# Norms behind both feed-forward stages summed with a token per partition, the first four tiles of V as one group, and the output turned before it is normalised

## The edit

The squares of both norms behind the feed-forward stages are summed by matmuls whose stationary side is the block of squares and whose moving side is one column of ones, so that a sum stands in the partition of its token, as 128x4 for a half of the tokens. Root and reciprocal act on these few columns. Behind the first stage the result is spread back over all partitions by four transposes of a broadcast column. Behind the second, the scaled blocks are turned first, and the reciprocal then multiplies each row as a scalar, in the same instruction that adds the shift. GpSimd adds only the first four blocks of each half; the other four are added by TensorE. V's tiles 0 to 3 walk the feature blocks together in four banks. The sample tokens' matmuls take 512 columns instead of twice 256. Squares, late residual updates and the splits of V's weights are reordered around it; the state rows' copies move from VectorE to ScalarE.

```diff
@@ -106,9 +106,9 @@
-TAIL_SQUARES = ([(0, k, False) for k in range(4)] + [(1, k, False) for k in range(4)]
-                + [(0, 4, False), (0, 6, False), (1, 5, False), (1, 7, False), (0, 5, False), (0, 7, True),
-                   (1, 4, False), (1, 6, True)])
+TAIL_SQUARES = ([(c, k, False) for k in range(KH) for c in range(2)]
+                + [(0, 4, True), (0, 6, True), (1, 5, True), (1, 7, True), (0, 5, True), (0, 7, True),
+                   (1, 4, True), (1, 6, True)])
...
+    STAT = (6, 7, 6)
+    STAT_COLS = (slice(0, 4), slice(0, 4), slice(16, 17))
+    NORM_COLS = (slice(0, 4), slice(4, 8), slice(8, 9))
+    YBANK = (0, 3, 1, 4, 2, 5)
...
+            def scaled(c, k):
+                wait_residual(3, c, k)
+                blk_ = x2[:, k, c * PH:(c + 1) * PH]
+                nc.scalar.activation(blk_, blk_, ACT.Identity, scale=prompt_scalar(SCALEF, k)).then_inc(y_scaled, 1)
             def root(i, c):
                 act.wait_ge(sumsq_mm, i * 3 + c + 1)
+                if i % 2 == 1:
+                    nc.scalar.activation(nstd[:, NORM_COLS[c]], bank[STAT[c]][:, STAT_COLS[c]], ACT.Sqrt,
+                                         scale=1.0 / D, bias=epst[:, 0:1]).then_inc(std_ready, 1)
+                    return
                 b = ((6, 7, 5), (2, 5, 6), (6, 7, 6), (2, 5, 6))[i][c]
...
             def tail_of(f):
                 i = 2 * f + 1
-                squares(i, 8, 12)
...
+                if f == 1:
+                    squares(i, 10, 12)
+                    scaled(1, 0)
+                    scaled(1, 1)
+                    squares(i, 12, 14)
+                    for k in range(KH, KT):
+                        scaled(0, k)
+                    root(i, 0)
+                    scaled(1, 2)
+                    scaled(1, 3)
+                    squares(i, 14, 16)
+                    squares_of_samples(i)
+                    root(i, 1)
+                    for k in range(KH, KT):
+                        scaled(1, k)
+                    for b in range(2):
+                        act.wait_ge(rows_turned, 3 + b)
+                        nc.scalar.activation(tailrow[:, b * HALF:(b + 1) * HALF], bank[(2, 5)[b]][0:TAIL, :], ACT.Copy)\
+                          .then_inc(tail_ready, 1)
+                    root(i, 2)
+                    for b in range(2):
+                        act.wait_ge(y_turned, 8 + b + 1)
+                        nc.scalar.activation(yrow[:, NT - 1, b * HALF:(b + 1) * HALF], bank[YBANK[(8 + b) % 6]][:, :],
+                                             ACT.Copy).then_inc(yrow_act, 1)
+                    return
+                v_split(0, E_K1[1])
+                squares(i, 10, 14)
                 root(i, 0)
+                v_split(1, E_P4[1])
+                act.wait_ge(ffn_mm, done(f, ALL - 1, EVENTS))
+                for k in range(KT):
+                    normalised(0, k)
+                    if k == 1:
+                        squares(i, 14, 15)
+                    elif k == 2:
+                        v_split(2, E_K1[1])
+                    elif k == 3:
+                        squares(i, 15, 16)
+                    elif k == 4:
+                        root(i, 1)
+                    elif k == 5:
+                        v_split(3, E_P4[1])
+                    elif k == 6:
+                        squares_of_samples(i)
+                for k in range(KT):
+                    normalised(1, k)
+                    if k == 1:
+                        root(i, 2)
+                act.wait_ge(xs_step, 6)
+                nc.scalar.activation(xn_hi[:, :, SEQ:TOK], n_sqs[1][:, :, :], ACT.Copy).then_inc(xn_hi_ready, 1)
+                v_split(4, E_P7[1])
+                v_split(5, E_P3[1])
...
             def reciprocal(i, c):
                 dve.wait_ge(std_ready, i * 3 + c + 1)
+                if i % 2 == 1:
+                    nc.vector.reciprocal(nrst[:, NORM_COLS[c]], nstd[:, NORM_COLS[c]]).then_inc(rstd_ready, 1)
+                    return
...
@@ -1967,63 +2049,90 @@
                 else:
                     scale_gain(SCALEF)
                 dve.wait_ge(mod_step, (5, 6)[f])
-                for rho in range(DOWN):
+                for rho in range(DOWN - 1):
                     down(rho)
...
+                if f == 1:
+                    late_snap0()
+                    out_rows(0, 0)
+                    late_z1()
+                    out_rows(0, 1)
+                    late_snap1()
+                    sample_update(1)
+                    for t in range(1, 3):
+                        for b in range(2):
+                            out_rows(t, b)
+                    reciprocal(i, 1)
+                    reciprocal(i, 2)
+                    for b in range(2):
+                        out_rows(3, b)
+                    samples_modulated(i, x2[:, :, SEQ:TOK], tmp, tmp)
+                    for t in range(4, NT - 1):
+                        for b in range(2):
+                            out_rows(t, b)
+                    return
+                for k in range(KT + 1):
+                    normalised(0, k)
+                    if k == 1:
+                        late_snap0()
+                    elif k == 2:
+                        v_split(1, E_P4[1])
+                    elif k == 3:
+                        late_z1()
+                        late_snap1()
+                    elif k == 4:
+                        v_split(2, E_P7[1])
+                        sample_update(1)
+                    elif k == 5:
+                        reciprocal(i, 1)
+                    elif k == 6:
+                        v_split(3, E_P3[1])
+                for k in range(KT + 1):
+                    normalised(1, k)
+                    if k == 3:
...
+            def normalised(c, k):
+                n = c * KT + k
+                cols = slice(c * PH, (c + 1) * PH)
+                if k < KT:
+                    if k == 0:
+                        dve.wait_ge(rstd_spread, c + 1)
+                    if n >= 2:
+                        dve.wait_ge(xn_lo_ready, n - 1)
+                    nc.vector.scalar_tensor_tensor(tbuf[:, k % 2, :], x2[:, k, cols], prompt_scalar(SCALEM, k),
+                                                   bank[STAT[c]][:, :], ALU.mult, ALU.mult).then_inc(t_ready, 1)
+                if k > 0:
+                    dve.wait_ge(xn_hi_ready, n)
+                    nc.vector.scalar_tensor_tensor(xn_lo[:, k - 1, cols], tbuf[:, (k - 1) % 2, :],
+                                                   prompt_scalar(SHIFTM, k - 1),
+                                                   xn_hi[:, k - 1, cols].bitcast(F32), ALU.add, ALU.subtract)\
+                      .then_inc(xn_lo_ready, 1)
+            def out_rows(t, b):
+                m = 2 * t + b if t < 4 else 2 * t + b + 2
+                if t % 4 == 0 and b == 0:
+                    dve.wait_ge(rstd_ready, 9 + t // 4 + 1)
+                    dve.wait_ge(shift_copied, 2)
+                dve.wait_ge(y_turned, m + 1)
+                cols = slice(b * HALF, (b + 1) * HALF)
+                nc.vector.scalar_tensor_tensor(yrow[:, t, cols], bank[YBANK[m % 6]][:, :], nrst[:, t:t + 1],
+                                               shift_rows[:, cols], ALU.mult, ALU.add).then_inc(yrow_dve, 1)
...
+            def row_sums(i, c, srcs, opens, ends):
+                cols = STAT_COLS[c]
+                for n, src in enumerate(srcs):
+                    for b in range(cols.stop - cols.start):
+                        last = nc.tensor.matmul(bank[STAT[c]][:, cols.start + b:cols.start + b + 1],
+                                                src[:, b * P:(b + 1) * P], ones[:, 0:1],
+                                                start=opens and n == 0 and b == 0,
+                                                stop=ends and n == len(srcs) - 1, skip_group_check=True)
+                if ends:
+                    last.then_inc(sumsq_mm, 1)
+            def early_sums(i, c):
+                if c == 1:
+                    pe.wait_ge(xs_written, i + 1)
+                else:
+                    pe.wait_ge(xs_written, i)
+                pe.wait_ge(acc_added, added(i, 8))
+                pe.wait_ge(squared, i * NSQ + (10, 12)[c])
+                row_sums(i, c, [acc[i][:, c, :], tsq[(8, 10)[c]], tsq[(9, 11)[c]]], True, False)
+            def late_sums(i, c):
+                pe.wait_ge(squared, i * NSQ + (14, 16)[c])
+                row_sums(i, c, [tsq[(12, 14)[c]], tsq[(13, 15)[c]]], False, True)
+            def sample_sums(i):
+                pe.wait_ge(squared_s, i + 1)
+                if i == 1:
+                    pe.wait_ge(t_ready, KT)
+                else:
+                    pe.wait_ge(std_ready, 3 * i + 1)
+                row_sums(i, 2, [sqs[i][:, k, :] for k in range(KT)], True, True)
+            def spread(i, c):
+                pe.wait_ge(rstd_ready, 3 * i + c + 1)
+                for b in range(4 if c < 2 else 1):
```

(212 more changed lines are left out.)

158 lines of the change are left out of this document (46 added, 112 removed).

## The computation

```python
def _rms(x, g):
    return x * lax.rsqrt(jnp.mean(x * x, axis=-1, keepdims=True) + EPS) * g
def _modulate(xn, shift, scale):
    return xn * (1.0 + scale[:, None, :]) + shift[:, None, :]
def _swiglu(x, w_gate, w_up, w_down):
    return (silu(x @ w_gate) * (x @ w_up)) @ w_down

x = x + 0.5 * g1 * _swiglu(mod(rms(x)), ...)      # feed-forward 1, D_FF 2816
x = x + gm * mixer(mod(rms(x)))                    # z = xn @ w_in; V is one slice of z
x = x + 0.5 * g2 * _swiglu(mod(rms(x)), ...)      # feed-forward 2
y = mod(rms(x))                                    # final norm, then y is stored
```

## The kernel as it stood

| what | value |
|---|---|
| time, median of 3 | 2582.8 us |
| profiled execution | 2580.92 us, span 2579.2 us |
| TensorE matmul busy | 2426.5 us, 94% |
| VectorE busy | 1688.2 us, 65% |
| ScalarE busy | 1058.8 us, 41% |
| GpSimd busy | 202.4 us, 8% |
| sample tokens' matmuls of 256 columns (L2391, L2393, L2395) | 1584 |
| one block of 128x512 in the first norm, VectorE (L2008, L2014) | 0.75 + 0.67 us |
| mean granted TensorE clock | 0.974 |
| last matmul of the first stage's down projection starts | 904.93 us |
| last matmul of the second stage's down projection starts | 2532.74 us |

### Profiler output for the unedited kernel

The page is one execution under the profiler, slowest core; times in us unless marked ns, Lnnn a source line. Parts: engine busy times, 40 slices in busy tenths (PEclk is TensorE's granted clock), DMA queues, the critical chain, the costliest instruction groups (busy, mean ns, idle before and its releaser), DMA issues.

```text
span 2579.2 us, 33343 instructions
## 1 busy us (share of the span) xinstructions
PE 2426.5 (94%) x12144; PEld 2065.1 (80%) x12144; DVE 1688.2 (65%) x2635; ACT 1058.8 (41%) x1818; POOL 202.4 (8%) x223
## 2 busy tenths in 40 slices
PE   7899999999999969999999998978999999989995
PEld 3578777787788747999999998967788788878884
DVE  4967666766566774666666666159666767666666
ACT  3544444444333442443334434125444444433334
POOL 3000000100000110010011110110000000000002
PEclk9999999999999989999999999988999999999998
DMA  9245544556865432312222223122554543496531
GB/s 360 75 144 168 184 151 151 173 172 219 316 224 210 161 102 73 130 47 61 61 61 61 61 61 134 44 106 80 180 162 149 177 149 115 166 339 257 220 131 76
DMA packets 245125, 381.11 MB, mean 148 GB/s; under 512 B 16641, under 2 KB 158137, under 8 KB 243462
## 3 DMA queue, kind: packets, MB, share of 16 engines
q1 hardware_dynamic: 232302, 345.15, 38.6%
q0 software_dynamic: 10240, 33.56, 4.6%
q10 hardware_dynamic: 2456, 0.75, 0.1%
HBM read 262.93 MB, written 116.47 MB: 147 GB/s over the span
## 4 chain that ended last, share of the span: by engine, by line
PE 69%; DVE 16%; DMA 5%; issue 4%; ACT 3%; POOL 1%; SPq 1%; DVEq 0%; ACTq 0%; POOLq 0%
PE bank L466 20%; PE bank L467 20%; PE bank L468 20%; DMA h_dram<-stage_lo 3%; DVE u_lo L543 3%; PE bank L2395 2%; PE bank L2393 2%; PE bank L2391 2%; POOL acc L968 1%; DVE stage_lo L1717 1%; DVE wraw L570 1%; DVE ada_lo L1732 1%; PE bank L2411 1%; DVE h L1725 1%; PE bank L2413 1%
## 5 line engine op out<-in xcount | busy, mean ns | idle before, releaser
L466 PE MATMUL bank<-ops,u_hi 128*128 128x512 f32 x1232 | 489.0, 397 | 22.9 <-ACT g L1142 12.1
L543 DVE TENSOR_TENSOR u_lo<-wraw,u_hi 128x512 fp32r<-128x512 f32 (+2 forms) x532 | 318.8, 616 | 291.1 <-ACT u_hi L537 289.7
L467 PE MATMUL bank<-ops,u_hi 128*128 128x512 f32 x1232 | 485.5, 394 | 0.0
L468 PE MATMUL bank<-ops,u_lo 128*128 128x512 f32 x1232 | 483.3, 392 | 0.0
L466 PE MATMUL bank<-xn_hi,w_hi 128*128 128x384 f32 x1152 | 388.1, 337 | 15.7 <-DVE xn_lo L2230 9.7
L537 ACT ACTIVATE u_hi<-wraw 128x512 fp32r<-128x512 f32 (+2 forms) x532 | 291.5, 567 | 248.8 <-PE bank L468 181.5
L467 PE MATMUL bank<-xn_lo,w_hi 128*128 128x384 f32 x1152 | 385.9, 335 | 0.0
L468 PE MATMUL bank<-xn_hi,w_lo 128*128 128x384 f32 x1152 | 385.8, 335 | 0.0
L466 PEld LDWEIGHTS bank<-ops,u_hi 128*128 128x128 f32 x1232 | 234.7, 191 | 85.2 <-ACT g L1142 13.3
L468 PEld LDWEIGHTS bank<-ops,u_lo 128*128 128x128 f32 x1232 | 234.0, 190 | 50.5
L467 PEld LDWEIGHTS bank<-ops,u_hi 128*128 128x128 f32 x1232 | 234.8, 191 | 47.4
(11 more groups left out here) (287 smaller groups left out, 4419.2 us busy)
## 6 DMA issues: line engine op xcount, KB each, us to landing
h_dram<-stage_hi SPq DMA_DIRECT2D x154, 256.0 KB, 2.4
h_dram<-stage_lo SPq DMA_DIRECT2D x154, 256.0 KB, 2.7
ada_raw<-in_w_ada POOLq DMA_DIRECT2D x96, 256.0 KB, 3.3
raw<-in_w_in SPq DMA_DIRECT2D x48, 512.0 KB, 4.7
wraw<-in_w_ffn_gate SPq DMA_DIRECT2D x44, 512.0 KB, 3.9
wraw<-in_w_ffn_up SPq DMA_DIRECT2D x44, 512.0 KB, 5.0
wraw<-in_w_ffn_down SPq DMA_DIRECT2D x48, 384.0 KB, 4.3
x<-x_dram SPq DMA_DIRECT2D x6, 2304.0 KB, 11.8
```

Of the source, the lines that this page charges most:

```text
L466: nc.tensor.matmul(out, hi, mov_hi, start=first, stop=False, skip_group_check=True)
L467: nc.tensor.matmul(out, hi, mov_lo, start=False, stop=False, skip_group_check=True)
L468: return nc.tensor.matmul(out, lo, mov_hi, start=False, stop=last, skip_group_check=True)
L543: nc.vector.tensor_tensor(unit(u_lo, u, n), unit_source(u, n), unit(u_hi, u, n).bitcast(F32), ALU.subtract).then_inc(u_lo_ready, 1)
```

## Forecast, written ahead of the run

TensorE was taken to bound both feed-forward stages and V, standing idle while a norm runs between them. The terms summed as 2582.8 - 24 - 19 - 5.5 + 2 = 2536 us, range 2524 to 2549 us.

## Measured

Run time stayed within half a per cent, down by 0.29%.

The changed kernel takes 2574.73 us (median of 17 runs, 2567.73 to 2583.53) against 2582.54 us of the kernel before: a ratio of 0.9971, 95% interval 0.9963 to 0.9979. It is faster, by 7.8 us and not by 47. The page after gives a span of 2572.9 us, TensorE busy 2435.5 us (95%), GpSimd 182.6 us where it was 202.4, and a mean granted clock of 0.973 where it was 0.974 (the share of its full speed that TensorE was granted).

What follows compares the result with a forecast made beforehand.

Steps and rivals of the forecast that it cites:

- sums, root, reciprocal, spread and first block: Norm behind the first stage, before V: small sums through first normalised block were put at 6 us together.
- the extra sums: Added TensorE work: turning the shift and these additional sums were to cost about 2 us.
- V's early start: Behind the first stage: V, effectively starting 36 us behind it, would need only 12 us of that, minus 24 us.
- The end: Behind the second stage: last matmul to last row copy would fall from 40 us to 21 us, minus 19 us.
- The sample matmuls: Sample tokens' matmuls with 512 columns instead of twice 256: 792 pairs times 0.007 us, minus 5.5 us.
- The strongest way to the other side: Samples wait for four weight units, weight splits held back: 38 rounds lose 1.5 us each, 57 us, 2593 us; slower 0.02.

## Afterwards

### Why the prediction was wrong

**What was measured.** The change was predicted to take 2582.8 us to 2536 us (2524 to 2549); it took 2574.73 us, a gain of 7.8 us, ratio 0.9971 (0.9963 to 0.9979).

**The main cause.** The sums that replaced GpSimd's additions and the wide reciprocals are many small matmuls on TensorE, the engine that already sets the time. Each sum of 128 tokens is a float32 matmul with a 128x128 stationary block and one moving column; the trace shows it as two matmuls with two weight loads, 0.105 us each at the full clock (16 in 1.68 us) and 0.20 us at half (24 in 4.91 us). They take 13.0 us of the path at the first norm and 16.15 us at the second. With four of five blocks left out of the prompt's sums at the first norm alone the kernel took 2560.6 us, at the second alone 2565.7 us: 14.2 and 9.1 us less than the changed kernel. With all sums kept but the four late blocks of squares of each half in fp32r (the type of the big matmuls' operands), for which each sum needs one pass instead of two, it took 2559.3 us, 15.4 us less than the changed kernel.

**The step of the prediction that failed.** It put sums, root, reciprocal, spread and first block at 6 us and "the extra sums" with the turned shift at 2 us. Those two terms should have held 29.2 us for the sums alone. The trace of before has no sum of one column, but it has the samples' eight float32 sums of 128 columns in the first norm:

```profile
918.98 2.06 PE L2330 MATMUL bank<-sqs,ones 128*128 128x128 f32 x16 [0.58 <-ACT sqs L1074]
```

That is two records for each sum, 0.13 us each. The number of matmuls in the diff (40 sums per norm for the prompt, 8 for the samples) times two such steps is an estimate of 2 x 48 x 2 x 0.13 = 25 us. The Trainium skill, "TensorE: Matmul & The Clock Gate", section "LDWEIGHTS (loading the stationary operand)", gives the time of a weight load in ns as its columns over 1.2, which for 128 columns is an estimate of 107 ns. The trace of the changed kernel agrees by the step of the sums at the full clock, 0.105 us; at half clock the step is 0.20 us.

**V's early start.** The prediction said that V could start soon behind the stage on half the tokens. That was right: its first matmul comes 3.3 us behind the stage's last, before 26 us. But the prediction missed that V's first six tiles fill the six banks and that the first eviction stands behind the whole norm in ScalarE's order: 9.0 us pass before the seventh tile starts. With the samples' root, reciprocal and spread moved ahead it is 3.6 us and the kernel took 2567.1 us, 7.6 us less; runs of the two kernels at the same granted clock differ by about 2 us only, so the worth of this wait lies between the two.

**The end.** The prediction sized it by VectorE's sixteen half rows, 21 us from the last matmul to the last row copy, where it had been 40. It took 36 us, since the rows wait for TensorE, which sums for 11.9 us after the stage's end, and from 4.3 us behind the stage's last matmul the granted clock is half for 27.3 us. VectorE's rows are on the chain too, but the sum had no term for TensorE's own work there beyond the 2 us of the extra sums.

**The sample matmuls.** The prediction priced them by the step from start to start, 5.5 us for all, against the 130 us that their durations suggest. Put alone on the kernel before they gave 6.0 us (ratio 0.9979, 0.9970 to 0.9987). This term was right for the part alone, though it hangs on a third digit: the steps as they are printed, twice 0.12 us against 0.23 us, give 0.01 us a pair and 7.9 us. The strongest way to the other side, that each round would lose time because the samples wait for all four weight units, did not happen in the first stage, whose gate and up rounds are 4.0 us shorter in the changed kernel's trace. In the second stage they are 2.5 us longer than before, where with the sample matmuls alone they are 2.2 us shorter; TensorE waits 9.8 us there for the pieces of the conditioning matrix that VectorE splits, and 5.8 us with the sample matmuls alone. This loss of 4.8 us was in no term, and its cause is open.

**The sum again.** 39 us of the predicted 47 did not come. The sums on the chain are 29.2 us, less the 8 us allowed for them and the start: 21 us of the 39. The new wait before V's seventh tile and the 4.8 us in the second stage's gate and up rounds are further parts, and the clock is not separated from either. By the two traces the first stage's down projection is 7.3 us longer and V, to its last eviction, ends 11.1 us sooner behind it: 3.9 us, where 24 were predicted. The second stage's down projection is 4.9 us longer and the end 6.7 us shorter: 1.8 us, where 19 less 2 were predicted. With four of five prompt blocks left out of both norms' sums and the samples moved, the kernel took 2545.1 us, 29.6 us less than the changed one. That lies inside the predicted range, but with sums left out that the change needs.

### What to carry to other kernels

Moving a reduction to TensorE is not free where TensorE sets the time: count the matmuls and price each by its step in the trace, not by its columns. Here a matmul of one column still loaded its whole 128x128 stationary block, 0.105 us a pass, and a float32 one did so twice. When a stage behind a norm is let start early, follow its banks to the first eviction and see what stands ahead of that in the evicting engine's order. And when a change bundles a small certain gain with a large uncertain one, run the small one alone: here it measured 6.0 us where the whole gave 7.8. Then look for it again in the trace of the whole: in one of the two stages it was no longer there.

### What the runs showed of the hardware

TensorE's granted clock stayed at half (0.50, 1.2 GHz) while the engine was shown busy. Busy time by stretch of the kernel after (us, busy and count of PE, PEld, DVE, ACT, POOL, granted clock, DMA share, GB/s):

```profile
896.00:905.00 9.00, 9.00 (x37) 8.22 (x36) 2.54 (x4) 1.90 (x4) 0.00 (x0) 0.50 0.24 77
...
2540.00:2550.00 10.00, 10.00 (x49) 10.00 (x49) 1.50 (x2) 1.48 (x4) 0.00 (x0) 0.50 0.01 2
2550.00:2560.00 10.00, 5.97 (x26) 5.16 (x26) 5.36 (x8) 2.33 (x6) 0.00 (x0) 0.50 0.59 224
```

From 2537.4 us on it is at half for 27.3 us on end. It fell during a wait of about 3 us (to 2538.19 us) and stayed through one-column sums and 128-column transposes, which from 2540 to 2550 us leave no gap in the records; from 2550 to 2560 us TensorE is busy for 6 of 10 us. Before the change, with wide float32 sums and idle time there, it was at half for 21.8 us of the 46 us behind the stage, in pieces.

The spread of the changed kernel's runs, 2567.73 to 2583.53 us, goes with the clock: the runs up to 2571.07 us have a mean granted clock of 0.975, those from 2581.1 us on 0.969 or 0.970. The kernel before spread over 4.4 us only. What sets the clock in one run rather than another was not tried. A difference of a few us between two versions of this kernel is therefore read beside their granted clocks.
